# Attention on eight cores: other steps for the projections of keys, values and queries

### Which function is being tuned?

```
MLA_HEADS, MLA_NOPE_DIM, MLA_ROPE_DIM, MLA_V_DIM = 8, 64, 32, 64

qh = (rmsnorm(cq, mla_q_norm) @ w_uq).reshape(B, S, MLA_HEADS, MLA_QK_DIM)
q = jnp.concatenate([qh[..., :MLA_NOPE_DIM], rope(qh[..., MLA_NOPE_DIM:], positions)], axis=-1)
kvh = (rmsnorm(ckv, mla_kv_norm) @ w_ukv).reshape(B, S, MLA_HEADS, MLA_NOPE_DIM + MLA_V_DIM)
k_rope = rope(kr[:, :, None, :], positions)
k = jnp.concatenate([kvh[..., :MLA_NOPE_DIM],
                     jnp.broadcast_to(k_rope, (B, S, MLA_HEADS, MLA_ROPE_DIM))], axis=-1)
v = kvh[..., MLA_NOPE_DIM:]
mla_out = mla_causal(q, k, v)   # softmax(q k^T / sqrt(96), causal) v
```

### What does the change do?

It replaces the rule that gives each unit its step by a table: `FIRST_AT` for the first pair, `UNITS_AT` for the other three. A negative step lies in the pair before. The first pair's blocks 4 to 15 and its queries of group 3 are projected ahead of the stage, as before. A wait is added on VectorE ahead of the rotated queries, for the units before them.

```diff
+    FIRST_AT = {"K": {3: 5, 2: 15, 1: 17, 0: 7},
+              "V": {3: 4, 2: 19, 1: 22, 0: 12},
+              "Q": {2: 25, 1: 9, 0: 30},
+              "R": {2: 27, 1: 55, 0: 44}}
+    UNITS_AT = {"K": {15: -80, 14: -43, 13: -108, 12: -54, 11: -36, 10: -33, 9: -56, 8: -58, 7: -12, 6: -8, 5: -20, 4: -22, 3: 16, 2: 22, 1: 8, 0: 26},
+              "V": {15: -84, 14: -62, 13: -103, 12: -18, 11: -30, 10: -50, 9: -26, 8: -40, 7: 4, 6: -2, 5: 13, 4: -6, 3: 19, 2: 1, 1: 6, 0: 29},
+              "Q": {3: -110, 2: -96, 1: -77, 0: -92},
+              "R": {3: -106, 2: -69, 1: -46, 0: -74}}
     unit_at = {}
     for p_ in range(4):
-        t0 = 144 * p_
-        late = [(kind, k) for k in (3, 2, 1, 0) for kind in "KV"]
-        for i, (kind, k) in enumerate(late):
-            unit_at[t0 + 9 + 2 * i] = (kind, p_, k)
-        if p_ == 0:
-            for i, (kind, g) in enumerate([(kind, g) for g in (2, 1, 0) for kind in "QR"]):
-                unit_at[t0 + 25 + 2 * i] = (kind, 0, g)
-        if p_ < 3:
-            for i, (kind, g) in enumerate([(kind, g) for g in (3, 2, 1, 0) for kind in "QR"]):
-                unit_at[t0 + 38 + 3 * i] = (kind, p_ + 1, g)
-            for i, (kind, k) in enumerate([(kind, k) for k in (15, 14, 13, 12) for kind in "KV"]):
-                unit_at[t0 + 67 + (2 * i if i < 7 else 22)] = (kind, p_ + 1, k)
-            for i, (kind, k) in enumerate([(kind, k) for k in (11, 10, 9, 8) for kind in "KV"]):
-                unit_at[t0 + (110 + 2 * i if i < 4 else 124 + 2 * (i - 4))] = (kind, p_ + 1, k)
-            for i, (kind, k) in enumerate([(kind, k) for k in (7, 6, 5, 4) for kind in "KV"]):
-                unit_at[t0 + (136 + 2 * i if i < 4 else 145 + 2 * (i - 4))] = (kind, p_ + 1, k)
+        for kind, at in (UNITS_AT if p_ else FIRST_AT).items():
+            for k, step in at.items():
+                assert 144 * p_ + step not in unit_at
+                unit_at[144 * p_ + step] = (kind, p_, k)
...
             else:
+                e.wait_ge(v_pj, number_at[t])
                 put_rotated(p_, k, src).then_inc(v_pj, 1)
```

### Where does the old version spend its time?

One profiled execution on the slowest core, in us unless ns is written; L12 is line 12 of the kernel. 1 busy time (PEld: TensorE's weight loads), 2 busy tenths in 40 slices (PEclk: granted clock), 3 DMA queues, 4 the chain that ended last, 5 costly groups with the idle time before them and its releaser, 6 DMA issues.

```text
span 1753.4 us, 29784 instructions; the slowest of 8 cores (1746.3 to 1753.4 us)
## 1 busy us (share of the span) xinstructions
PE 1651.4 (94%) x9280; PEld 799.3 (46%) x9280; DVE 911.2 (52%) x1767; ACT 976.0 (56%) x1466; POOL 360.2 (21%) x457
## 2 busy tenths in 40 slices
PE   3899999999889999999999999979999999999998
PEld 1455555555544444445445433433444444444343
DVE  2677877777756566648447522882112112121276
ACT  3545545445568898898888899762121111121254
POOL 2456555564460000000000100001020010100222
PEclk8999999999989999999999999999999999999999
DMA  9744444443120000000000393569220110202754
GB/s 272 213 109 121 121 121 122 120 115 105 27 37 1 1 1 1 1 1 1 1 1 1 49 163 67 182 245 177 58 96 1 48 73 1 91 30 61 180 168 145
DMA packets 39798, 145.85 MB, mean 83 GB/s; under 512 B 4192, under 2 KB 4576, under 8 KB 36448
## 3 DMA queue, kind: packets, MB, share of 16 engines
q1 hardware_dynamic: 28800, 102.99, 17.3%
q0 software_dynamic: 10848, 40.97, 13.9%
HBM read 156.59 MB, written 28.31 MB: 105 GB/s over the span
## 4 chain that ended last, share of the span: by engine, by line
PE 70%; DVE 10%; ACT 8%; issue 6%; DMA 3%; POOL 2%; SPq 0%; DVEq 0%; ACTq 0%; POOLq 0%
PE ps L284 14%; PE ps L1046 9%; PE ps L1409 9%; PE ps L1384 9%; PE ps L1386 9%; ACT arena L1076 6%; PE ps L1033 5%; PE ps L1031 5%; PE ps L1422 3%; DVE arena L600 2%; DMA arena<-w_in 1%; PE ps L968 1%; PE ps L972 1%; POOL arena L770 1%; PE ps L977 1%
## 5 line engine op out<-in xcount | busy, mean ns | idle before, releaser
L1076 ACT ACTIVATE arena<-ps 128x1024 bf16<-128x1024 f32 (+1 forms) x576 | 533.1, 974 | 71.1 <-PE ps L1031 39.1
L284 PE MATMUL ps<-arena 128*128 128x512 bf16 (+2 forms) x1920 | 387.2, 354 | 35.8 <-ACT arena L426 29.9
L1046 PE MATMUL ps<-arena 128*128 128x512 bf16 (+3 forms) x1280 | 332.6, 349 | 13.5 <-DVE arena L1161 13.3
L284 PEld LDWEIGHTS ps<-arena 128*128 128x128 bf16 x1920 | 181.6, 98 | 193.8 <-issue 47.8
L1471 ACT ACTIVATE arena<-ps 128x512 f32<-128x512 f32 x88 | 52.5, 597 | 244.4 <-PE ps L1386 244.3
L1555 DVE TENSOR_TENSOR arena<-arena,ps 128x512 bf16<-128x512 f32 x88 | 60.5, 688 | 239.6 <-ACT arena L1471 239.3
L1046 PEld LDWEIGHTS ps<-arena 128*128 128x128 bf16 x1280 | 117.1, 97 | 140.8 <-issue 34.9
L1031 PE MATMUL ps<-arena 96*128 96x512 bf16 (+3 forms) x640 | 167.7, 352 | 9.9 <-ACT arena L1076 4.5
L1384 PE MATMUL ps<-arena 128*128 128x512 bf16 x704 | 170.7, 384 | 4.1 <-DVE arena L1555 4.1
L1033 PE MATMUL ps<-arena 128*128 128x512 bf16 (+3 forms) x640 | 164.0, 345 | 7.0 <-ACT arena L1076 4.9
L1386 PE MATMUL ps<-arena 128*128 128x512 bf16 x704 | 168.7, 380 | 0.0
(11 more groups left out here) (201 smaller groups left out, 2130.1 us busy)
## 6 DMA issues: line engine op xcount, KB each, us to landing
arena<-x_all SPq DMA_DIRECT2D x80, 512.0 KB, 3.4
arena<-xt_all POOLq DMA_DIRECT2D x16, 1024.0 KB, 9.6
hs<-arena SPq DMA_DIRECT2D x32, 512.0 KB, 3.2
arena<-hs SPq DMA_DIRECT2D x32, 512.0 KB, 4.4
arena<-w_in SPq DMA_DIRECT2D x8, 1024.0 KB, 15.7
out<-arena SPq DMA_DIRECT2D x16, 512.0 KB, 2.9
arena<-w_gate POOLq DMA_DIRECT2D x8, 704.0 KB, 24.6
arena<-w_up POOLq DMA_DIRECT2D x8, 704.0 KB, 30.3
```

What stands on the lines that cost most here:

```text
L284: ins = e.matmul(pbank(c, pos)[:, 0:ncol], lhsT=XT[c % 2][:, kc, slot * 128:(slot + 1) * 128], rhs=w_in3[:, kc, c0:c0 + ncol], start=(kc = ...
L1046: ins = e.matmul(ACC[run(t) % 2][:, 512 - w:512], lhsT=VV[:, blk, 64 * a:64 * a + 128], rhs=pr[:, j, :], start=(first(t) and j == 0), stop ...
L1076: e.activation(out=prob_view(t), in_=score_view(t), func=AF.Exp).then_inc(a_ex, 1)
```

### How fast was the old version?

| what | us |
|---|---|
| device time, median of 3 runs | 1754.8 (1754.45 to 1939.87) |
| device time of the profiled execution | 1755.02 |
| span of its slowest core | 1753.4 |
| TensorE busy in the span | 1651.4 (94%) |
| ScalarE busy | 976.0 (56%) |
| VectorE busy | 911.2 (52%) |
| attention, first to last exponential | 502.60 to 1106.79 |

### What was expected?

The prediction took ScalarE's exponentials, with TensorE nearly level, to bound the attention stage. Savings of 9 us for each middle pair, 10 for the first and 2 for the last summed to 30 us: 1725 us, range 1711 to 1743.

### Did it help?

About level: a run takes 0.21% less time than it did.

The kernel after takes 1751.41 us (median of 15 runs) against 1755.57 us before; the ratio is 0.9979, with a 95% interval of 0.9971 to 0.9988. That is 4 us faster, and clear of the noise, where 30 us were forecast. Some executions of either kernel took 1807 us or more; the medians include them, the ratios leave them out.

What follows compares the result with a forecast made beforehand.

Steps and rivals of the forecast that it cites:

- What bounds the stage: Attention stage: ScalarE's exponentials take 533.1 us, TensorE runs nearly level; ScalarE idles 71.1 us, nearly all waiting for score products.
- wider spacing hides a projection: Full steps: about 0.1 us of slack each, so a keys or values projection every four steps is nearly hidden.
- late keys: Key projections for blocks 2 and 0 stand in their readers' step; TensorE waits for two casts of 0.69 us.
- bunching was worth 11 us a pair: Middle head pairs take about 151 us, the last 140; about 11 us is bunching's price with mask waits, 2 kept.
- waits for masks: Attention stage: values products wait 13.3 us in all for masks queued on VectorE behind casts and reciprocals.
- the warning: Strongest way to slower: late key casts and fuller VectorE queues cost 2 us at eight places, spacing gives nothing: 1771 us.

### Why the forecast size was wrong

The main cause of the outcome: the new table gains some 15 us of the attention stage, and gives 10 us back at six places of its own making. (A unit is the projection of keys, values or queries for one block; a pair is two heads, in 144 steps.) In each of the last three pairs the projections of keys for blocks 2 and 0 stand in the very step whose scores read them; ScalarE then stops for 2.08 us in place of the 0.3 us that other units of keys cost. With those two units three and two steps earlier (and the values of block 3 in the step that came free), the kernel took 1742.46 us, against 1751.41 us for the change and 1755.57 us before it. The stage alone takes 604.2 us before, 599.5 us after, and 589.4 us with the two units earlier.

Point by point:

- **What bounds the stage: right.** The forecast said that ScalarE's exponentials (533 us) set the floor and TensorE's products come close to it, so that only ScalarE's idle time could be won. Its busy time stayed (533.1 to 533.3 us) and its idle time fell from 71.1 to 66.2 us, about as much as the stage gained. (The row of 22 exponentials in 20.61 us, taken for steps without a projection, holds one projection and three narrower steps. In a clean row a full step takes 0.96 us, so this changed little.)
- **That wider spacing hides a projection: this is the step that failed.** The forecast took the 0.1 us by which TensorE is quicker than ScalarE in a full step as a balance that grows over the steps: every four steps, a projection of 0.43 us would be paid. It isn't saved up. The scores have two buffers, so TensorE can't issue the scores of step t + 2 before the exponential of step t has ended, however long it has been ahead. In the kernel after, a query projection costs ScalarE 0.49 us seven steps behind the projection before it and 0.49 us four behind, as it did every three steps before; keys and values cost 0.28 to 0.30 us three to five steps apart and 0.25 us two apart. With the late keys mended and eight projections of each pair drawn together to two steps from a neighbour, the kernel took 1739.14 us where it had taken 1742.46 us with the wider spacing, so the wide spacing was worth nothing. In this kernel the scores' two buffers take four banks of PSUM, the sums two and the projections two. The Trainium skill, "PSUM — Partial Sum Buffer" (Specifications (TRN2)), counts 8 banks in a partition. By that a third score buffer would have to take another's place; none was tried.
- **What does lower the price.** It hangs on how much is put between two scores at once. With the late keys mended and each projection cut into pieces of some 0.21 us in different steps, the kernel took 1732.07 us, 10.4 us below the same kernel with whole projections (1742.46 us).
- **That bunching was worth 11 us a pair: wrongly read.** The forecast took the difference of two window lengths, 151 us for a middle pair and 140 us for the last. The second window, 961 to 1101 us, ends before the pair does (1106.79 us): by its exponentials the last pair takes 146.2 us, so the difference is 5 us and not 11. Nor is it a price of order: a middle pair carries 40 projections and the last 12, and with the same ten projections in steps 6 to 29 the last pair takes 29.6 us there where a middle pair takes 26.7 to 26.9, so the pairs differ in other things too. With the late keys mended, a middle pair takes 146.9 us: 4.4 us, and not 9, were in the table.
- **The waits for masks: right, and the largest part of the gain that was isolated.** The forecast named the 13.3 us in which values products wait for a mask behind other work of VectorE. They fell to 4.6 us. A run is the steps of one head and one group of queries, and its first six are masked. Moving just the last two query projections of a pair (in the three pairs that have them) away from the first steps of a run, in the kernel before, gave 4.5 us (1751.05 us). By the start times of the exponentials, 10.8 of the 15 us lie where the waits for masks of over 1 us lay: steps 60 to 65 of the first three pairs (7.6 to 5.7 or 5.8 us each), steps 30 to 41 of the first pair (15.5 to 12.5 us) and steps 6 to 11 of the last (10.4 to 8.1 us). In the first two the mask stood behind the turning of queries, in the last behind casts, copies and reciprocals (there a wait of 1.2 us is left). Projections left these steps too, so not all of it need be the masks'. Only the place at step 60 was tried by itself; the other two, and the remaining 4 us, are read from the traces and not isolated.
- **The late keys: seen, and put at a far too low chance.** The forecast told of two casts of 0.69 us in the step that needs the keys, as a way to a slower kernel, at about 2 us each and eight places. There are six places, at 1.6 us of wait and about 1.7 us of cost each (10.1 us by the stage). The mechanism and its size could be read from the diff and the length of a cast; it belonged in the sum, as a term of 10 us, and not only in the warning.

With both terms in it the sum would have been: 15 us won, 10 lost, 5 in all. No run here shows that any of the 15 came from spacing. What stood in a row of the profile was the 13.3 us of waits for masks, of which 8.7 went.

### What carries over to other kernels?

Before filler work is spread out for an engine that is nearly level with another, ask how many steps ahead it may run: with two buffers the slack of earlier steps is lost, and what counts is how much stands between two of the products that the other engine waits for, so cut the filler into smaller pieces rather than move it apart. For every producer that is moved later, write down the step that first reads its result, and the casts between: a projection of keys in the step of its reader cost 2.08 us here, two steps earlier the 0.24 us that any other costs. And don't put work with a long tail on the in-order engine that also does a short, urgent job, just ahead of that job: moving two projections of each pair away from there gave as much as the new table of 134.

### What did the runs show of the hardware that was not expected?

The cost of an exponential that starts late doesn't all show as idle time: 21 exponentials of a row without pauses or projections take 20.14 us, 0.96 us each, while a group of three behind a pause has 2.94 us and a group of one 1.02 us. The record of a full exponential is 1.02 us long everywhere; in a row it overlaps the next one's.

```profile
999.86 20.14 ACT L1073 ACTIVATE arena<-ps 128x1024 bf16<-128x1024 f32 x21
```

So a projection costs about 0.06 us more than the pause in brackets says: with one every three steps the exponentials recur every 3.22 us where 2.88 are needed, 0.34 us and not 0.28. Two key projections right behind a run's masked steps cost less than others: the group of eight exponentials that holds them (747.23 to 755.20 us in the kernel after) has only two pauses, of 0.13 and 0.12 us, too short to split the row, and takes 7.97 us, 0.3 us over its 7.7. Why, no run here tells.
